# The up projection of a SwiGLU FFN: second pass over the weight slices in reverse, FFN input scaled by ScalarE alone from the middle tiles on, first sums and low parts spread

## What was changed

In the second pass the slices are taken from 21 down to 0. Its first unit uses the slice that the last unit of the first pass used, with the high and low parts already there; so there are 43 loads and splits of a slice instead of 44, none of them during unit 21. From the second group on (tiles 3 to 7 by their numbers) ScalarE scales all eight blocks of a transposed tile, and VectorE none. The seven high and low parts of the first half of the inputs, all made at step 4 of the last group, are now made two at a time at steps 4 to 7; the sums of the second half move from step 6 to step 7.

```diff
+        XN_FROM, NV = 11, NU - 1
+        def up_of(n):
+            return (n, n) if n < KF else (n - 1, NU - 1 - n)
+        def next_w(n):
+            return n + 1 if n < KF - 1 else n if KF <= n < NU - 1 else None
...
             def load_block(place, n, up, k):
-                col = n % KF * P + up * DFF
+                col = (n if n < KF else NV - 1 - n) * P + up * DFF
...
             def h2_act(n):
-                for k in range(KD // 2):
+                for k in range(KD // 2 if n < 3 else KD):
...
             def W_high(i, n):
-                    act.wait_ge(s_upps, 7 * (n - 1) + i + 1)
+                    act.wait_ge(s_upps, 7 * (n - 1 if n < KF else n) + i + 1)
...
-                    if k == 4 and g == 2:
-                        for i in range(7):
+                    if k >= 4 and g == 2:
+                        for i in range(2 * k - 8, min(2 * k - 6, 7)):
                             H_high(0, i)
...
-                    if n < NU - 1:
-                        W_high(i, n + 1)
+                    if next_w(n):
+                        W_high(i, next_w(n))
...
                     if k == 5:
-                        h2_dve(mine[0])
+                        if g == 1:
+                            h2_dve(mine[0])
                         norm_x1(mine[2])
-                    if g == 2 and k == 7:
-                        for j in range(4):
-                            W_sum(j, 0)
-                    if k > 5:
+                    if g == 1 and k > 5:
                         h2_dve(mine[k - 5])
-                    if g == 2 and k == 4:
-                        for i in range(7):
+                    if g == 2 and k >= 4:
+                        for i in range(2 * k - 8, min(2 * k - 6, 7)):
                             H_low(0, i)
-                    if g == 2 and k == 6:
+                    if g == 2 and k == 7:
                         H_sums(1)
+                        for j in range(4):
+                            W_sum(j, 0)
...
-                if at in ((8, 3), (9, 3)):
-                    h2_dve(at[0] - 2)
...
-                    if i < 2 and n < NU - 1:
-                        W_sum(i + 1, n + 1)
+                    if i < 2 and next_w(n):
+                        W_sum(i + 1, next_w(n))
-                    if n < NU - 1:
-                        W_low(i, n + 1)
+                    if next_w(n):
+                        W_low(i, next_w(n))
...
             def h2_transpose(n):
-                    pe.wait_ge(s_hTd, n)
+                    pe.wait_ge(s_hTd, min(n, 3))
...
             def up_product(n, i):
-                out, (w_hi, w_lo) = ps[:, up_bank(i, n), 0:w], w_pair(i, n)
+                out, (w_hi, w_lo) = ps[:, up_bank(i, n), 0:w], w_pair(i, up_of(n)[0])
```

More of the change, by code:

```diff
@@ L534, in build @@
         S1p, S3p, S4p = (room(33888 + x * 512, 2, 256) for x in range(3))
-        XN_FROM = 11
+        XN_FROM, NV = 11, NU - 1
[3 more added lines that the diff above has]
+            return n + 1 if n < KF - 1 else n if KF <= n < NU - 1 else None
         def w_pair(i, n):
@@ L995, in _ @@
             load_A12(1)
-            for n in range(2, NU):
+            for n in range(2, NV):
                 sp.wait_ge(s_wlo, MIX_W + 7 * (n - 1) + 1)
@@ L1137, in split_a @@
                 if rnd == 1 and step == 0:
-                    pool.wait_ge(s_wlo, MIX_W + 7 * NU)
+                    pool.wait_ge(s_wlo, MIX_W + 7 * NV)
                     pool.wait_ge(s_updve, 5 * KF)
@@ L1392, in h2_act @@
                 act.wait_ge(s_hT, n + 1)
-                for k in range(KD // 2):
+                for k in range(KD // 2 if n < 3 else KD):
                     for dst, a, z in h2_dest(n, k):
-                        ins = nc.scalar.activation(dst, ps[:, b, k * P + a:k * P + z], ACT.Identity,
+                        ins = nc.scalar.activation(dst, ps[:, b + k // 4, k % 4 * P + a:k % 4 * P + z], ACT.Identity,
                                                    scale=sc2[:, k, 0:1], bias=modT[:, 24 + k, 0:1])
@@ L2121, in h2_dve @@
             def h2_dve(n):
-                b = 5 if n >= 6 else 7
                 dve.wait_ge(s_hT, n + 1)
@@ L2125, in h2_dve @@
                     for dst, a, z in h2_dest(n, k):
-                        ins = nc.vector.tensor_scalar(dst, ps[:, b, (k - 4) * P + a:(k - 4) * P + z],
+                        ins = nc.vector.tensor_scalar(dst, ps[:, 7, (k - 4) * P + a:(k - 4) * P + z],
                                                       sc2[:, k, 0:1], modT[:, 24 + k, 0:1], ALU.mult, ALU.add)
@@ L2132, in H_sums @@
                 dve.wait_ge(s_hTa, 3 + half)
-                dve.wait_ge(s_hTd, 3 + half)
+                dve.wait_ge(s_hTd, 3)
                 b11, t1, t2, b21, t3, b22, t4 = (x[:, :, half * P:(half + 1) * P] for x in H_src)
@@ L2149, in H_sums_B @@
                     dve.wait_ge(s_hTa, NT)
-                    dve.wait_ge(s_hTd, NT)
                     dve.wait_ge(s_sh, 2)
@@ L2249, in up_mul @@
             def up_mul(n, j):
-                c, f = divmod(n, KF)
-                w, row = HW[c], (aTA, aTB)[c][:, f, :]
+                c = n // KF
+                w, row = HW[c], (aTA, aTB)[c][:, up_of(n)[1], :]
                 dve.wait_ge(s_upact, 5 * n + 4 + j)
@@ L2305, in _ @@
                         up_mul(n, 1)
-                    if n < NU - 1:
-                        W_low(i, n + 1)
[L2308 to L2311, removed]
+                    if next_w(n):
+                        W_low(i, next_w(n))
+                    if i == 2 and next_w(n):
+                        W_sum(3, next_w(n))
+                    if i == 6 and n + 1 < NU and next_w(n + 1):
+                        W_sum(0, next_w(n + 1))
                     if n == KF - 1:
@@ L2922, in _ @@
             pe.wait_ge(s_hTa, 6)
-            pe.wait_ge(s_hTd, 6)
             for n in range(NU):
                 for i in range(7):
-                    pe.wait_ge(s_wlo, MIX_W + 7 * n + i + 1)
+                    pe.wait_ge(s_wlo, MIX_W + 7 * up_of(n)[0] + i + 1)
                     if n == 0:
@@ L2957, in _ @@
                     pe.wait_ge(s_hTa, 8)
-                    pe.wait_ge(s_hTd, 8)
                     for k in range(KD):
```

## The computation

```python
x = x + ga1 * rms_norm(merged @ w_out, g_post_mix)
h = rms_norm(x, g_pre_ffn) * (1.0 + sc2) + sh2
gate, up = jnp.split(h @ w_up, 2, axis=-1)
x = x + ga2 * rms_norm((jax.nn.silu(gate) * up) @ w_down, g_post_ffn)
```

## The kernel as it stood

| | |
|---|---|
| time before, median of 3 | 1983.51 us |
| the profiled execution's own time | 1983.62 us |
| its span in the trace | 1981.8 us |
| TensorE busy | 1897.0 us (96%) |
| VectorE busy | 1134.9 us (57%) |
| ScalarE busy | 716.1 us (36%) |
| up projection: share of the chain that ended last | 18% (line 2918) |
| mean granted TensorE clock | 0.984 |

### One profiled run, no edit

One profiled execution on the slowest core, in us unless ns is written; L12 is line 12 of the kernel. 1 busy time (PEld: TensorE's weight loads), 2 busy tenths in 40 slices (PEclk: granted clock), 3 DMA queues, 4 the chain that ended last, 5 costly groups with the idle time before them and its releaser, 6 DMA issues.

```text
span 1981.8 us, 31146 instructions
## 1 busy us (share of the span) xinstructions
PE 1897.0 (96%) x11801; PEld 1486.7 (75%) x11801; DVE 1134.9 (57%) x2176; ACT 716.1 (36%) x1400; POOL 382.2 (19%) x482
## 2 busy tenths in 40 slices
PE   6999999998999999899999998899999999999998
PEld 3588877775666666566666776899999999888876
DVE  2444333475656565654312269899898888434354
ACT  2322210133434444412201046665565555323232
POOL 0000021132323232233000142000000000356653
PEclk8999999998999999999999999999999999999999
DMA  9344000013543000087434354243323333336453
GB/s 362 134 163 138 22 22 22 22 45 125 142 136 97 21 3 23 17 228 199 120 91 132 117 190 161 86 125 90 107 87 108 106 107 107 135 121 191 127 192 107
DMA packets 220641, 224.43 MB, mean 113 GB/s; under 512 B 11365, under 2 KB 188749, under 8 KB 217998
## 3 DMA queue, kind: packets, MB, share of 16 engines
q1 hardware_dynamic: 220494, 222.45, 36.6%
HBM read 210.07 MB, written 33.30 MB: 123 GB/s over the span
## 4 chain that ended last, share of the span: by engine, by line
PE 85%; DVE 7%; issue 2%; ACT 2%; DMA 1%; POOL 1%; SPq 0%; DVEq 0%; ACTq 0%; POOLq 0%
PE ps L2918 18%; PE ps L2819 12%; PE ps L2404 9%; PE ps L2672 5%; PE ps L2425 5%; PE ps L2860 5%; PE ps L2862 5%; PE ps L2861 5%; PE ps L2623 3%; PE ps L2662 3%; PE ps L2640 3%; DMA arena<-in_w_ada 1%; PE ps L2364 1%; DVE arena L2178 1%; DVE W_lo L2186 1%
## 5 line engine op out<-in xcount | busy, mean ns | idle before, releaser
L2918 PE MATMUL ps<-H_hi,W_hi 128*128 128x260 f32 (+1 forms) x1132 | 321.1, 284 | 15.8 <-DVE const L2247 15.8
L2918 PE MATMUL ps<-H_lo,W_hi 128*128 128x260 f32 (+1 forms) x1132 | 319.7, 282 | 0.0
L2918 PE MATMUL ps<-H_hi,W_lo 128*128 128x260 f32 (+1 forms) x1132 | 319.6, 282 | 0.0
L2918 PEld LDWEIGHTS ps<-H_hi,W_hi 128*128 128x128 f32 x1132 | 214.3, 189 | 17.9 <-issue 13.2
L1148 POOL CAST ra_hi<-arena 128x128 fp32r<-128x128 f32 (+2 forms) x112 | 58.6, 535 | 825.8 <-DVE W_lo L2186 473.0
L2186 DVE TENSOR_TENSOR W_lo<-arena,W_hi 128x512 fp32r<-128x512 f32 x283 | 194.9, 689 | 37.6 <-ACT W_hi L1418 35.1
L2918 PEld LDWEIGHTS ps<-H_lo,W_hi 128*128 128x128 f32 x1132 | 214.5, 189 | 0.0
L2918 PEld LDWEIGHTS ps<-H_hi,W_lo 128*128 128x128 f32 x1132 | 214.3, 189 | 0.0
L1418 ACT ACTIVATE W_hi<-arena 128x512 fp32r<-128x512 f32 x283 | 175.9, 627 | 69.2 <-PE ps L2918 61.9
L2860 PE MATMUL ps<-rw_hi,ra_hi 128*128 128x512 f32 x480 | 192.0, 400 | 6.8 <-DVE rw_lo L2032 6.7
L2404 PE MATMUL ps<-arena,hT 128*128 128x261 f32 (+2 forms) x768 | 194.2, 407 | 3.4 <-ACT hT L1196 2.5
(11 more groups left out here) (448 smaller groups left out, 3311.1 us busy)
## 6 DMA issues: line engine op xcount, KB each, us to landing
arena<-in_w_up SPq DMA_DIRECT2D x176, 256.0 KB, 3.1
hT<-in_w_down SPq DMA_DIRECT2D x65, 512.0 KB, 3.4
arena<-in_w_ada SPq DMA_DIRECT2D x12, 2048.0 KB, 8.0
arena<-in_w_out SPq DMA_DIRECT2D x24, 512.0 KB, 4.0
arena<-in_w_in SPq DMA_DIRECT2D x17, 512.0 KB, 4.3
past_cmp<-in_cache_cmp_kv SPq DMA_DIRECT2D x64, 128.0 KB
past_slc<-in_cache_slc_kv SPq DMA_DIRECT2D x64, 128.0 KB
arena<-past_cmp SPq DMA_DIRECT2D x8, 1024.0 KB, 6.7
```

The costliest lines, as they stand in the source:

```text
L2918: ins = nc.tensor.matmul(out, a[:, k // 2, block], h[:, k, 0:w], start=(i in (0, 1, 3) and k == 0 and j == 0), stop=(k == 3 and j == 2), s ...
```

## On the chip

The edit hardly moved the run time (-0.15%).

The change makes the kernel a little faster: 1980.86 us median of 17 runs (1977.27 to 1985.68) against 1983.51 us for the kernel before (17 runs, 1982.36 to 1986.74). The ratio is 0.9985 with a 95% interval of 0.9978 to 0.9992, so 1.6 to 4.4 us are gained. Forecast were 1976.0 us, with a range of 1970.5 to 1980.5 us; the measured median lies just above it, and the gain of 0.15% falls under "within 0.2%", which had a chance of 0.14.

The account below looks back on a forecast made before the run. The prediction took TensorE to bound the kernel, with gains only where it waits for VectorE: -5 us at the turn, -1 at tiles 6 and 7, -1.5 before the up projection, -7.5 in all, to 1976.0 us (8 in 10: 1970.5 to 1980.5).

Parts of the forecast that it names:

- the turn: Where the passes meet and VectorE is full: of 5.5 us lost by TensorE nearly all comes back, -5 us.
- The other parts of the change: ScalarE's scaling at tiles 6 and 7, -1 us, and the work before the up projection, -1.5 us.
- 48 missing matmuls: In three 5 us windows at the turn, 20 + 23 + 5 matmuls short of 44 each; at 0.114 us, 5.5 us.
- Tiles 6 and 7: Up projection: TensorE idles 1.45 + 0.70 us while VectorE scales; ScalarE takes over, about half comes back, -1 us.
- Ahead of the up projection: Transpose of tile 4 waits 2.99 us; tile 3 done around 1219.6, not 1220.5 us; about 1 us, perhaps clock: -1.5 us.
- its account of how it could miss: Doubled scaling delays last rows' high parts; VectorE starts unit 0 late, 3 us idle plus as much clock: about 1984.5 us.

## Afterwards

### Why the prediction was right about the turn and wrong about the rest

**What the time is made of.** The kernel went from 1983.51 to 1980.86 us (ratio 0.9985, 0.9978 to 0.9992), and the cause is the turn of the passes. The reversed second pass reuses the slice that is already split, so VectorE no longer has to prepare a slice in the unit in which it makes the low parts of the second pass's inputs. The stretch that holds the turn, from a wait in unit 11 of the up projection to the first matmul of the down projection, fell from 321.31 to 316.52 us, by 4.8 us. With the reversal alone it fell by the same 4.8 us, and the time to 1977.65 us (ratio 0.9967). The other parts of the change, expected to bring 2.5 us, brought none: without the reversal the kernel takes 1984.96 us (ratio 1.0003, 0.9994 to 1.0012).

**The turn: right, in cause and size.** The prediction counted 48 missing matmuls around the turn and expected 5 us back; 4.8 us came by the traces. By the ratios the turn is worth about 6.5 us on its own and about 3.6 us within the whole change, so the medians bracket that size and do not fix it. TensorE's wait there, which VectorE ended, shrank from 3.31 to 0.37 us (first the kernel before, then after):

```profile
1476.20 0.55 PE L2918 MATMUL ps<-H_hi,W_hi 128*128 128x256 f32 x1 [3.31 <-DVE const L2247]
1475.28 0.35 PE L2921 MATMUL ps<-H_hi,W_hi 128*128 128x256 f32 x1 [0.37 <-DVE const L2252]
```

The clock, before 0.66 on the mean of the 5 us in which this wait ended, stayed at 1.00.

**Tiles 6 and 7: wrong in sign.** The failed step is "ScalarE has 3 us free in 10 there and takes them over", for a gain of 1 us. Free time in a window is not free time at the moment it is needed. Before, the two engines scaled a tile side by side, ScalarE 8 operations in 2.46 us and VectorE 8 in 2.10 us for tile 6, and TensorE waited 1.45 and 0.70 us in these two units:

```profile
1335.44 2.46 ACT L1395 ACTIVATE arena<-ps,modT,sc 128x4 f32<-128x4 f32 x8
1335.60 2.10 DVE L2126 TENSOR_SCALAR arena<-ps,sc,modT 128x4 f32<-128x4 f32 x8
1338.18 0.35 PE L2918 MATMUL ps<-H_hi,W_hi 128*128 128x256 f32 x1 [1.45 <-DVE const L2247]
1349.92 0.36 PE L2918 MATMUL ps<-H_hi,W_hi 128*128 128x256 f32 x1 [0.70 <-DVE const L2247]
```

With ScalarE alone the 16 run one after the other, 4.82 us in one block ahead of the next high part of a weight. The transpose of tile 7, which waits for the end of the block, held TensorE for 2.21 us, and VectorE sat idle for 4.79 us until that high part, with an add behind it in its queue. TensorE's waits in these units rose from 2.15 to 3.17 us, and the stretch around them, from a long wait in unit 1 to the one in unit 11, from 121.26 to 122.31 us: a loss of 1.05 us in place of a gain of 1.

Each way of testing this part shows about 1 us in that stretch: added to the reversal alone it cost 1.23 us, and taken out of the whole change it gave back 0.78 us. The medians moved by more, by 3.4 us when it was added (1977.65 to 1981.06 us, ratio 0.9987) and by 3.5 us when it was taken out (1980.86 to 1977.38 us, ratio 0.9967). That is not to be read as the price of the tiles: with ScalarE still scaling them alone, and only the sums of the second half of the inputs made one step earlier again, the median was 1977.08 us. The rest is not shown, and it is not a slow clock in these units: in the profiled executions of the whole change and of the reversal with this part, both within 0.2 us of their medians, the clock behind the wait of 2.21 us stayed at 1.00.

The Trainium skill says in Perfetto Trace Analysis, section Tensor Engine Instruction (MATMUL, LD_WEIGHTS), that VectorE's and ScalarE's queues are strictly first in, first out. The trace agrees: the add behind the low part started only at 1342.49 us, when the wait of 4.79 us was over:

```profile
1341.88 0.69 DVE L2191 TENSOR_TENSOR W_lo<-arena,W_hi 128x512 fp32r<-128x512 f32 x1 [4.79 <-ACT W_hi L1425]
1342.49 0.41 DVE L2252 TENSOR_TENSOR const<-const,ps 128x256 f32<-128x256 f32 x1
```

**Ahead of the up projection: the local step right, the gain not.** The prediction had tile 3 scaled at 1219.6 us and the trace has 1219.66. The closeness is in part luck: this trace runs 0.7 us later than that of the kernel before already ahead of anything that was changed. The wait for the transpose of tile 4 shrank from 2.99 to 1.52 us. The clock in the 5 us from that transpose on, 0.50 before, was 1.00 after:

```profile
1220.53:1225.53 5.00, 5.00 (x16) 4.33 (x17) 4.63 (x9) 2.54 (x5) 0.00 (x0) 0.50 0.40 162
1219.76:1224.76 5.00, 5.00 (x26) 3.69 (x27) 2.43 (x3) 5.00 (x12) 0.44 (x1) 1.00 0.50 201
```

Counted from the same matmul in the second group of `w_out` rows, TensorE began the up projection 2.8 us earlier (70.83 us after it instead of 73.59). The forecast took 1.5 us of that as gain. None arrived: the stretch from that matmul to the end of the long wait in unit 1 went from 98.15 to 98.49 us. The failed step is that TensorE's arrival was taken for the end of this stretch. Units 0 and 1 are paced by VectorE: in all eight traces (the kernel before, the whole change and six mixtures of the two) the long wait in unit 1 ends 29.1 us after VectorE's first low part of a weight, though TensorE began its first product anywhere between 70.4 and 73.6 us after that matmul. VectorE is busy for 27.5 of these 29.1 us, before and after alike.

And VectorE started no earlier, 69.39 us after that matmul against 69.05 (at 1231.59 us in the trace before, at 1232.66 us after):

```profile
1231.59 0.68 DVE L2186 TENSOR_TENSOR mer_fr<-arena,mer_fr 128x512 fp32r<-128x512 f32 x1
...
1232.66 0.69 DVE L2191 TENSOR_TENSOR mer_fr<-arena,mer_fr 128x512 fp32r<-128x512 f32 x1
```

It was freed of three blocks of scaling, 1.36 us each or 4.1 us, and waited 0.97 + 1.68 + 2.35 = 5.0 us for ScalarE's high parts, which now stood behind eight scalings each. The prediction named both the delayed high part and the later sums and, in its account of how it could miss, a late start of VectorE by 3 us of idle time; but its sum gave them no price: the 1.5 us are more than the 1 us of shorter wait that it worked out. With the sums moved back from step 7 to step 6, where they fill most of the idle time, VectorE started 1.47 us earlier and the wait in unit 1 ended 1.46 us earlier. The median fell to 1977.08 us (ratio 0.9966), by 3.8 us, and what the other 2.3 us are is not shown.

**The sum.** Forecast: -5 - 1 - 1.5 = -7.5 us. Measured by stretches, in the same order: -4.8 + 1.05 + 0.3 = -3.4 us. The two later terms account for nearly all of the miss, by about 2 us each. The medians differ by 2.65 us and the two profiled executions by 2.6 us; between these two the remaining 0.7 us were lost ahead of the first change, where both kernels do the same.

### What to carry to other kernels

Before work is moved to an engine with idle time, look at what stands behind it in that engine's queue and who waits for that: two engines doing halves side by side were done in 2.46 us where one alone took 4.82 us, and an average of 6.35 us busy in 10 does not show it. Where a stall moves away from TensorE, find the engine that paces the next stretch and ask whether it starts earlier; 2.8 us of earlier arrival were worth nothing here. At a boundary where two preparations fall into one unit, reuse what already lies in place: that alone gave the 4.8 us.

### What the runs showed of the hardware

The same wait cost differently from one profiled execution to another. TensorE waited 2.21 us for the transpose of tile 7 in two kernels that both scale it by ScalarE alone, and the 5 us from that transpose on differ. First the whole change with tiles 3 to 5 shared again, then the reversal with tiles 6 and 7 by ScalarE:

```profile
core 0: us, PE busy (x) PEld busy (x) DVE busy (x) ACT busy (x) POOL busy (x), PEclk, DMA share, GB/s
...
1342.21:1347.21 5.00, 5.00 (x30) 5.00 (x31) 4.55 (x9) 2.79 (x6) 0.00 (x0) 0.66 0.00 0
...
1341.18:1346.18 5.00, 5.00 (x43) 5.00 (x44) 4.55 (x9) 3.69 (x8) 0.00 (x0) 1.00 0.00 0
```

In the first the granted clock is 0.66 on the mean of 5 us (1.00 is 2.4 GHz) and 30 matmuls ran; in the second it stayed at 1.00 and 43 ran. The same two kernels behind the long wait in unit 1, of 3.19 and 3.18 us:

```profile
1261.33:1266.33 5.00, 5.00 (x23) 5.00 (x24) 3.38 (x8) 2.04 (x4) 0.00 (x0) 0.50 0.00 0
...
1261.65:1266.65 5.00, 5.00 (x30) 5.00 (x31) 3.38 (x8) 2.48 (x6) 0.00 (x0) 0.69 0.00 0
```

The stretch from that wait to the one in unit 11 is 124.53 us in the first and 122.47 us in the second. Of these 2.06 us, 1.36 had built up by the end of the next wait, of 0.62 us in unit 2, and 0.7 came from the transpose of tile 7 on, where shorter waits later took up part of the loss.

The down projection starts with a wait of 1.83 or 1.84 us in all eight traces. In the 20 us from its end, the clock was 0.91 in five traces and 1.00 in three. First the whole change, then the whole change with tiles 6 and 7 shared again:

```profile
1700.59:1720.59 20.00, 20.00 (x76) 15.40 (x77) 10.41 (x17) 4.62 (x5) 5.86 (x6) 0.91 0.43 155
...
1699.83:1719.83 20.00, 20.00 (x83) 15.49 (x84) 10.51 (x17) 4.62 (x5) 8.52 (x8) 1.00 0.44 159
```

From this wait to the end of the span the first took 278.5 us and the second 277.1 us, with the same code. The whole change with only the sums made one step earlier, which has ScalarE alone on tiles 6 and 7, is among the three at 1.00; so these traces do not show that the sharing caused the difference.

So a wait is worth itself plus, in some executions, a spell of slow clock. Single executions of the whole change lie up to 8 us apart, and their mean granted clocks go with it: 0.989 in the one of 1977.27 us, 0.986 or 0.987 in the fourteen from 1978.62 to 1983.55 us, 0.983 in the two of 1985.5 and 1985.7 us. This does not settle the 3.4 us by which the median rose when tiles 6 and 7 were given to ScalarE: at a mean clock of 0.986 on either side, the reversal alone took 1977.2 to 1977.9 us in three executions, and with these tiles by ScalarE 1979.5 to 1981.5 us in five. One step in the last digit of the mean clock stands for more than 1 us here (0.983 lies some 5 us above 0.987), so it is too coarse to tell whether the clock is the rest.

The Trainium skill says in TensorE: Matmul & The Clock Gate, section What's actually happening, that this clock has two levels, set by how busy TensorE has been of late, and that the number of slow matmuls varies between runs of one kernel. The rows agree with the levels, with 1.00 and, over 5 us, 0.50 as the extremes, and the mean clocks of the seventeen executions, 0.983 to 0.989, with the second.
